# Moving a depthwise convolution later, in half tiles, with eight weight chunks multiplied unsplit in float32

## The diff under test

- The convolution's eight tiles go from chunks 32 to 45 to chunks 43, 45, ... 57, behind the attention's last softmax. Each tile is done in two halves of 33 tokens, with one product buffer of half the size, and its sum overwrites the input `c_near` in place.
- The eight chunks at those places (`PLAIN`) are not split: ACT and DVE do nothing for them, and PE multiplies them as they are, in plain float32 (`plain`, four matmuls), with an unsplit copy of the scaled input (`mix_plain`).
- The layer norm goes from chunks 46 to 58 to chunks 58 to 70, below the attention's projection, which now comes first for all four column blocks (`MIX_ORDER`); the mixing by the gates follows later.
- Two 8 KB regions become slots from chunk 7 on (the second only up to chunk 41, where the second half of the gates lies after it); the slot in the convolution's input region opens at chunk 71 instead of 46.

```diff
-MIX_ORDER = [(w, n, q) for pair in (0, 2) for w in range(2) for n in (pair, pair + 1) for q in range(2)]
+MIX_ORDER = [(w, n, q) for w in range(2) for n in range(DQ) for q in range(2)]
+PLAIN = (43, 45, 47, 49, 51, 53, 55, 57)
+HALVED = [c for c in range(N_CHUNKS) if c not in PLAIN]
+MIX_COPY_AT = 8
-CONV_AT = (32, 34, 36, 38, 41, 43, 44, 45)
-CONV_BIAS_AT = (39, 46)
+CONV_AT = (43, 45, 47, 49, 51, 53, 55, 57)
+CONV_BIAS_AT = (50, 59)
-LN_MEAN_AT = 46
-LN_SUB_AT = 49
-LN_VAR_AT = 50
-LN_ROOT_AT = 53
-LN_SPREAD_AT = 54
-LN_SCALE_AT = 57
-SILU_AT = 58
+LN_MEAN_AT = 58
+LN_SUB_AT = 61
+LN_VAR_AT = 61
+LN_ROOT_AT = 65
+LN_SPREAD_AT = 65
+LN_SCALE_AT = 68
+SILU_AT = 69
+C_HIGH_AT = 70
...
             + [(24, 78)]
-            + [(46, N_CHUNKS - 14)]
-            + [(C_OF["v", 0, DQ - 1], N_CHUNKS)]
-            + [(46, N_CHUNKS)]
+            + [(71, N_CHUNKS - 14)]
+            + [(V_END - 1, N_CHUNKS)] * 2
+            + [(V_END - 1, 41)]
             + [(47, N_CHUNKS)] * 3
...
-        conv_prod = [at(f"conv_prod{n}", [MIX, CONV_K], F32, o) for n, o in enumerate((r_gates[1], r_kv + 24 * KB))]
+        conv_prod = at("conv_prod", [MIX // 2, CONV_K], F32, r_rope_k)
-        conv = at("conv", [KC, MIX], F32, r_rope_k)
+        conv = c_near[:, :, 0:MIX]
...
             def split(c):
+                if c in PLAIN:
+                    return
...
-                dve.tensor_tensor(conv_prod[tile % 2][:, :, :], rows, taps, ALU.mult).then_inc(conv_multiplied, 1)
-                dve.tensor_reduce(conv[:, tile, :], conv_prod[tile % 2][:, :, :], AX.X, ALU.add).then_inc(conv_summed, 1)
+                for half in range(2):
+                    part = slice(MIX // 2 * half, MIX // 2 * half + MIX // 2)
+                    rows = bass.AP(near.tensor, near.offset + MIX // 2 * half,
+                                   [near.ap[0], [1, MIX // 2], [1, CONV_K]])
+                    if tile + half > 0:
+                        dve.wait_ge(conv_summed, 2 * tile + half)
+                    dve.tensor_tensor(conv_prod[:, :, :], rows, taps, ALU.mult).then_inc(conv_multiplied, 1)
+                    dve.wait_ge(conv_multiplied, 2 * tile + half + 1)
+                    dve.tensor_reduce(conv[:, tile, part], conv_prod[:, :, :], AX.X, ALU.add).then_inc(conv_summed, 1)
...
+            def plain(c, ps, k0, first, last):
+                pe.wait_ge(mix_copied, 1)
+                pe.wait_ge(chunk_loaded[RING_SLOT[c]], 16 * RING_TURN[c])
+                for kk in range(KQ):
+                    ins = pe.matmul(ps, mix_plain[:, k0 + kk, :], w_raw[RING_SLOT[c]][:, block_cols(kk)],
+                                    start=first and kk == 0, stop=last and kk == KQ - 1)
+                ins.then_inc(chunk_used, 1)
...
-                if i in (8, 10):
-                    mix((i - 8) // 2)
-                if i in (12, 14):
-                    m_lows((i - 12) // 2)
+                if i == 13:
+                    mix(0)
+                if i == 15:
+                    mix(1)
+                    m_lows(0)
```

More of the change, by code:

```diff
@@ L108 @@
 LOADS = {0: KQ, LAST_C: 2}
+PLAIN = (43, 45, 47, 49, 51, 53, 55, 57)
+HALVED = [c for c in range(N_CHUNKS) if c not in PLAIN]
+HIGH_AT = {c: n % N_HIGH for n, c in enumerate(HALVED)}
+HIGH_BEFORE = {c: HALVED[n - N_HIGH] for n, c in enumerate(HALVED) if n >= N_HIGH}
+PLAIN_END = PLAIN[-1] + 1
 COL = {}
@@ L232 @@
 KV_SLOT = NEAR_SLOT + 1
-PROD_SLOT = KV_SLOT + 1
-V_SLOT = PROD_SLOT + 1
+GATE_SLOT = KV_SLOT + 2
+V_SLOT = GATE_SLOT + 1
 K_SLOT = V_SLOT + 3
@@ L258 @@
 BIAS_FREE = max(c for c in range(MIX_C + 4 * DQ) if RING_SLOT[c] == BIAS_SLOT) + 1
+GATE_FREE = max(c for c in range(MIX_C) if RING_SLOT[c] == GATE_SLOT) + 1
 NEAR_FREE = max(c for c in range(N_CHUNKS) if RING_SLOT[c] == NEAR_SLOT) + 1
@@ L267, in pieces_done @@
 def pieces_done(c, kk=KQ - 1):
-    before = c + sum(KQ - 1 for b in PIECED if b < c)
+    before = sum(b < c for b in HALVED) + sum(KQ - 1 for b in PIECED if b < c)
     return before + (kk + 1 if c in PIECED else 1)
@@ L311, in build @@
         slot_at = ([r_ring + s * CHUNK * 4 for s in range(N_RING)] + [r_att, r_x, r_x, r_k, r_bias, r_cn]
[L312 removed]
+                   + [r_kv + 16 * KB, r_kv + 24 * KB, r_gates[1]] + [r_v, r_kt, r_att, r_k])
         w_raw = [at(f"w_raw{s}", [CHUNK], F32, o) for s, o in enumerate(slot_at)]
@@ L328, in build @@
         glu = at("glu", [2, CONV_CH], F32, r_x)
-        loc_sq = at("loc_sq", [KD, LOC], F32, r_k + 2 * KB)
+        loc_sq = at("loc_sq", [KD, LOC], F32, r_cn)
         q_sq = at("q_sq", [HEADS, HD], F32, r_att)
@@ L338, in build @@
         loc_high = at("loc_high", [KD, LOC], F32R, r_loc)
-        loc_x = at("loc_x", [KD, LOC], F32, r_cn)
-        loc_xg = at("loc_xg", [KD, LOC], F32, r_loc + KD * LOC * 4)
+        loc_x = at("loc_x", [KD, LOC], F32, r_k)
+        loc_xg = at("loc_xg", [KD, LOC], F32, r_v)
+        mix_plain = at("mix_plain", [KD, MIX], F32, r_cn + KC * LOC * 4)
         loc_low = at("loc_low", [KD, LOC], F32R, r_loc + KD * LOC * 4)
@@ L371, in build @@
         c_near = at("c_near", [KC, LOC], F32, r_cn)
-        conv = at("conv", [KC, MIX], F32, r_rope_k)
-        conv_tap = at("conv_tap", [KC, MIX], F32, r_rope_k + KC * MIX * 4)
+        conv = c_near[:, :, 0:MIX]
+        conv_tap = at("conv_tap", [KC, MIX], F32, r_rope_k)
         sq_junk = at("sq_junk", [1, WIDE], F32, r_gates[1] + 6 * KB)
@@ L460, in build @@
         loc_squared = sem("loc_squared")
+        mix_copied = sem("mix_copied")
         x_squared = sem("x_squared")
@@ L581, in load @@
                     sp.wait_ge(q_turned, 2)
-                elif s in (NEAR_SLOT, PROD_SLOT):
-                    sp.wait_ge(conv_summed, KC)
-                elif s == KV_SLOT:
+                elif s == NEAR_SLOT:
+                    sp.wait_ge(chunk_used, PLAIN_END)
+                    sp.wait_ge(c_low_ready, 2)
+                elif KV_SLOT <= s < V_SLOT:
                     sp.wait_ge(chunk_used, V_END)
@@ L751, in split @@
                     act.wait_ge(chunk_loaded[s], 16 * RING_TURN[c])
-                if c >= N_HIGH:
-                    act.wait_ge(chunk_used, c - N_HIGH + 1)
-                high = w_high[:, c % N_HIGH, :]
+                if c in HIGH_BEFORE:
+                    act.wait_ge(chunk_used, HIGH_BEFORE[c] + 1)
+                high = w_high[:, HIGH_AT[c], :]
                 if c not in PIECED:
@@ L777, in loc_squares, with mix_copy @@
                     act.activation(loc_sq[:, k, :], loc_x[:, k, :], ACT.Square).then_inc(loc_squared, 1)
+            def mix_copy():
+                act.wait_ge(loc_folded, 4)
+                act.activation(mix_plain[:, :, :], loc_xg[:, :, 0:MIX], ACT.Copy).then_inc(mix_copied, 1)
             def kv_high_of(k):
@@ L823, in conv_bias @@
                 for tile in range(4 * b, 4 * b + 4):
-                    act.wait_ge(conv_summed, tile + 1)
+                    act.wait_ge(conv_summed, 2 * tile + 2)
                     act.activation(conv[:, tile, :], conv[:, tile, :], ACT.Identity,
@@ L850, in c_store @@
                 if b == 0:
-                    act.wait_ge(loc_scaled, KQ)
+                    act.wait_ge(x_totalled, 1)
                 src = bank[C_BANK[b]][:, 0:4 * LOC].rearrange("p (i t) -> p i t", i=4)
@@ L900, in c_silu, with c_highs @@
                                    scale=col("ln_g", tile)).then_inc(c_swished, 1)
+            def c_highs():
                 act.wait_ge(c_swished, KC)
@@ L914, in _ @@
                     load_params()
+                if i == MIX_COPY_AT:
+                    mix_copy()
                 if i == BGLU_LOAD_AT:
@@ L935, in _ @@
                     if w == 1:
-                        act.wait_ge(conv_summed, KC)
+                        act.wait_ge(chunk_used, GATE_FREE)
                     act.dma_start(gates[w][0:MIX, :], b_in[GATE_G * WIDE + D * w:GATE_G * WIDE + D * w + D]
                                   .partition_broadcast(MIX)).then_inc(bgate_loaded, 16)
-                if i == LN_SUB_AT + 1:
+                if i == LN_SUB_AT:
                     dev_square()
@@ L985, in _ @@
                     act.dma_start(x_res[0:MIX, :], x_loc[0:MIX, :]).then_inc(xres_loaded, 16)
+                if MIX_C + i == SILU_AT:
+                    c_silu()
+                if MIX_C + i == C_HIGH_AT:
+                    c_highs()
                 if i in (1, 2, 4):
                     gate_sigmoid(N_GATE - 3 + (1, 2, 4).index(i))
-                if i in (12, 14):
-                    m_store((i - 12) // 2)
+                if i == 15:
+                    m_store(0)
             def h_squares(n):
@@ L1006, in _ @@
                 split(OUT_C + i)
-                if i in (4, 6):
-                    m_store(2 + (i - 4) // 2)
+                if i in (1, 4, 6):
+                    m_store(1 + (1, 4, 6).index(i))
                 if i in (10, 12):
@@ L1108, in split @@
             def split(c):
+                if c in PLAIN:
+                    return
```

(66 more changed lines are left out.)

6 lines of the change are left out of this document (2 added, 4 removed).

## The program it belongs to

```python
z = h @ W_in + b_in          # h = RMSNorm(x); columns [q | k | v | GLU 2*1024 | gates 2*2048]
A = attention(q, k, v) @ W_attn_o                      # 8 query heads, 4 kv heads
c = u * sigmoid(ug)                                    # GLU, (512, 1024)
c = depthwise_conv(c, w[31]) + bias                    # 31 taps along the tokens, per channel
C = silu(layernorm(c)) @ W_conv_o
x = x + (sigmoid(g_A) * A + sigmoid(g_C) * C) @ W_out
x = x + W_down(silu(dwconv3(h2 @ W_gate)) * (h2 @ W_val))
y = RMSNorm_final(x)                                   # all float32
```

## Baseline

| | before |
|---|---|
| median of 3 runs | 828.45 us (828.36 to 829.93) |
| profiled execution, its own time | 828.56 us |
| its span, slowest core / all cores | 826.8 us / 801.7 to 826.8 us |
| PE busy | 721.2 us (87%) |
| DVE busy | 676.6 us (82%) |
| ACT busy | 546.1 us (66%) |
| DMA moved | 248.99 MB, mean 301 GB/s |

### Its profile

One profiled execution on the slowest core, in us unless ns is written; L12 is line 12 of the kernel. 1 busy time (PEld: TensorE's weight loads), 2 busy tenths in 40 slices (PEclk: granted clock), 3 DMA queues, 4 the chain that ended last, 5 costly groups with the idle time before them and its releaser, 6 DMA issues.

```text
span 826.8 us, 8123 instructions; the slowest of 8 cores (801.7 to 826.8 us)
## 1 busy us (share of the span) xinstructions
PE 721.2 (87%) x3060; PEld 479.9 (58%) x3060; DVE 676.6 (82%) x573; ACT 546.1 (66%) x544; POOL 67.1 (8%) x54
## 2 busy tenths in 40 slices
PE   5899999999767899999999999886878787777776
PEld 4788876665444565566565666554555555554553
DVE  4876376877999987978888999887887878788886
ACT  4554555666674579765779867666676667666666
POOL 2552200500000010000020000000000000000000
PEclk9888888789799899999999999999999999999998
DMA  8999267998478799999999999999999999999992
GB/s 233 293 328 296 88 195 245 314 344 277 159 251 259 235 326 344 346 340 326 345 342 333 337 337 342 343 333 341 341 342 340 331 344 342 344 321 346 333 337 76
DMA packets 36605, 248.99 MB, mean 301 GB/s; under 512 B 4333, under 2 KB 5167, under 8 KB 6959
## 3 DMA queue, kind: packets, MB, share of 16 engines
q1 hardware_dynamic: 35314, 244.60, 88.5%
q10 hardware_dynamic: 1252, 3.87, 1.7%
HBM read 247.93 MB, written 0.52 MB: 301 GB/s over the span
## 4 chain that ended last, share of the span: by engine, by line
PE 40%; DMA 26%; issue 13%; DVE 13%; ACT 6%; SPq 1%; POOL 0%; ACTq 0%; POOLq 0%
DMA w_raw<-w_up_dram 17%; PE bank L1496 8%; PE bank L1497 8%; PE bank L1498 8%; DVE w_low L1113 7%; DMA w_raw<-w_down_dram 4%; ACT w_high L757 4%; PE bank L1522 4%; PE bank L1523 4%; PE bank L1524 4%; DMA g_fin<-g_final_dram 3%; DVE conv L1203 2%; DVE conv_prod L1199 2%; DMA w_raw<-w_in_dram 2%; PE bank L1507 1%
## 5 line engine op out<-in xcount | busy, mean ns | idle before, releaser
L1113 DVE TENSOR_TENSOR w_low<-w_raw,w_high 128x2048 fp32r<-128x2048 f32 x225 | 513.3, 2291 | 108.6 <-ACT w_high L757 107.2
L757 ACT ACTIVATE w_high<-w_raw 128x2048 fp32r<-128x2048 f32 x225 | 427.7, 1912 | 150.7 <-DMA w_raw<-w_up_dram 55.5
L1496 PE MATMUL bank<-w_high,loc_high 128*66 128x512 f32 (+1 forms) x224 | 96.1, 429 | 9.3 <-DVE w_low L1113 9.3
L1507 PE MATMUL bank<-w_high,u_pair 128*128 128x512 f32 x168 | 70.7, 421 | 29.4 <-DVE w_low L1113 28.9
L1497 PE MATMUL bank<-w_low,loc_high 128*66 128x512 f32 (+1 forms) x224 | 94.2, 421 | 0.0
L1498 PE MATMUL bank<-w_high,loc_low 128*66 128x512 f32 (+1 forms) x224 | 93.7, 418 | 0.0
L1507 PE MATMUL bank<-w_high,h_pair 128*128 128x512 f32 x176 | 72.6, 413 | 23.3 <-DVE w_low L1113 23.1
L1496 PE MATMUL bank<-w_high,h_high 128*66 128x512 f32 x176 | 70.3, 399 | 10.2 <-DVE w_low L1113 9.8
L1508 PE MATMUL bank<-w_low,h_pair 128*128 128x512 f32 x176 | 69.4, 394 | 0.0
L1498 PE MATMUL bank<-w_high,h_low 128*66 128x512 f32 x176 | 69.3, 394 | 0.0
L1497 PE MATMUL bank<-w_low,h_high 128*66 128x512 f32 x176 | 69.2, 393 | 0.0
(11 more groups left out here) (202 smaller groups left out, 888.7 us busy)
## 6 DMA issues: line engine op xcount, KB each, us to landing
w_raw<-w_up_dram SPq DMA_DIRECT2D x88, 1024.0 KB, 33.1
w_raw<-w_in_dram SPq DMA_DIRECT2D x63, 1024.0 KB, 9.9
w_raw<-w_down_dram SPq DMA_DIRECT2D x43, 1024.0 KB, 33.8
w_raw<-w_out_dram SPq DMA_DIRECT2D x16, 1024.0 KB, 22.6
w_raw<-w_attn_o_dram SPq DMA_DIRECT2D x8, 1024.0 KB, 20.4
w_raw<-w_conv_o_dram SPq DMA_DIRECT2D x8, 1024.0 KB, 20.5
kv_x<-xt_all_dram SPq DMA_DIRECT2D x3, 1024.0 KB, 16.8
gates<-b_in_dram ACTq DMA_DIRECT2D x2, 528.0 KB
```

Of the source, the lines that this page charges most:

```text
L757: act.activation(high, w_raw[s][:, :], ACT.Copy).then_inc(high_split, 1)
L1113: dve.tensor_tensor(low[:, :], raw[:, :], high, ALU.subtract).then_inc(low_split, 1)
L1496: pe.matmul(ps, high[:, k0 + kk, :], wh, start=start, stop=False)
L1507: pe.matmul(ps, both, w_high[:, c % N_HIGH, part], start=first and kk == 0, stop=False)
```

## Expected

Loads set the time from 286 us on; between 186 and 286 us DVE, freeing the ring's slots, did. 28 - 8 - 2 = 18 us gained, 828.5 - 18 = 810.5 us; 802 to 822 in 8 of 10 cases.

## Measured

Change in run time: -2.6%.

| | before | after |
|---|---|---|
| median | 828.59 us (828.36 to 829.93, 4 runs) | 808.26 us (805.89 to 809.64, 4 runs) |
| ratio | | 0.9742, 95% interval 0.9717 to 0.9767 |
| profiled span, slowest core | 826.8 us (core 4) | 806.2 us (core 6) |
| profiled span, mean of the cores | 814.5 us | 800.5 us |
| granted clock, by core | 0.945 to 0.981 | 0.841 to 0.902 |

What follows compares the result with a forecast made beforehand.

Steps and rivals of the forecast that it cites:

- The limit of 28 us: Between 186 and 286 us: DMA share 0.72, so 28 us of loads lost, the most that is to be had.
- DVE's account: Chunks 43 to 57: DVE about 56 us against 46 us of loads; free slots absorb most of the 10 us.
- PE's unsplit chunk at 3.4 us: Chunks 43 to 57: four plain products of 0.86 us, 3.4 us a chunk against 2.8 us split; 5 us more for eight.
- 8 us of the 28 stay: Chunks 32 to 43: PE's attention work and a 0.89 clock add about 0.7 us a chunk, so 8 us remain lost.
- Some 2 us: Later layer norm and mixing: they may add some 2 us.
- the sum: Whole kernel: 28 - 8 - 2 = 18 us gained, 828.5 - 18 = 810.5 us.
- The way to a slower kernel: PE at half clock in plain stretch, layer norm and mixing fill ring: 28 us lost again plus 5, 833 us; slower 0.07.

## Review

### Why the prediction was right, and where it was not

**The main cause.** Before, the loads of the weights stood still for about 30 us in all between chunks 40 and 70, since their ring of slots was full and slots came free only as DVE, busy for 92.56 of 100 us between 186 and 286 us, got through splits and convolution together. The change halves what they lose, from 31.8 to 14.9 us as the mean of the cores (to 7.2 us when the same kernel ran on another chip at full clock; this second comparison is called the repeat below), and everything behind runs at the pace of the loads, so the kernel ends earlier by that much less what is given back. It takes both parts. With the convolution moved but all chunks split, the kernel was at 0.9944 of the time before, since the stall moved along: 20.5 us were lost between chunks 70 and 95. With the eight chunks unsplit but the convolution left in the attention stretch, it was at 0.9959, with 31.2 us lost at the old place. Together they gave 0.9742 and, in the repeat, 0.9704, much more than the two parts' 0.6% and 0.4% added. That the unsplit chunks help through DVE and not through ACT, which they spare a copy each, is read from the busy times (36.69 us of DVE and 24.50 us of ACT in 40 us of the all-split run's stall); no run separated the two. The two extra ring slots are a smaller matter: without them the ratio was 0.9774.

**The limit of 28 us was sound.** The prediction took the idle DMA share of 186 to 286 us, 28 us, as the most that is to be had. Between chunks 40 and 70 the loads won 16.9 us, and 24.6 us in the repeat. Behind chunk 95 before and after need 408.2 and 409.0 us for the same loads. It is the limit of this one stall: from 66 to 146 us the share of the slowest core before was only 0.61 to 0.70 as well, which the prediction did not take up.

**DVE's account held.** The prediction reckoned 56 us of DVE work against 46 us of loads in chunks 43 to 57 and let the free slots take the difference. At full clock a pair of these chunks took 7.15 us, which is DVE's split and tile (2.28 + 4.88 us), against 6.2 us of loads, and yet the DMA share is 1.00 from 246 to 286 us with DVE busy for 39.48 of 40 us: the slots did take it. The half tiles cost 2.4 us more than whole ones (39.0 instead of 36.6 us), which the prediction had not counted. It also had PE's unsplit chunk at 3.4 us, where it took 3.6 us at full clock; neither shows in the time.

**Two terms were too small.** "8 us of the 28 stay" was put down to PE's attention work and its clock in chunks 32 to 43; 14.9 us stayed in the profile of the changed kernel. The place was right: as the mean of the cores 10.6 of them were lost before 60 MiB had landed, at 238.5 us, which is just when PE comes to the first unsplit chunk (235.3 to 243.8 us by core). The clock was lower than the 0.89 that the prediction took over from the kernel before: 0.82 to 0.91 by core. Within that profile the four cores at 0.90 to 0.91 needed 106.4 us for the loads from 45 to 75 MiB and the four at 0.82 to 0.86 needed 109.0, and the repeat at clock 1.00 lost 7.2 us. So about half of what stayed goes with the clock, and that half is PE's. The other half is not, or hardly: at full clock, leaving out a third of PE's products in these chunks saved 1.6 to 3.0 us. What holds the remaining 4 to 6 us was not tried. "Some 2 us" for the later layer norm and mixing was 5.1 us (1.9 to 7.0 us lost between chunks 70 and 95), and at least half of that stall is PE's work: with a third of the products left out in chunks 58 to 71 it was 3.8 us instead of the repeat's 7.9.

**Why the sum came out near all the same.** Forecast were 18 us and 810.5 us, measured 20.3 us and 808.26 us, and that this is so near owes something to luck. By what the loads won and gave back, 31.8 - 14.9 - 5.1, its sum would have been 11.8 us. As the mean of the cores the span fell by 14.0 us: 16.9 us won, 5.1 us given back, 2.2 us in small changes elsewhere. The slowest core fell by 20.6 us, because the slowest core before was one of two that had been granted 0.81 from 29 to 188 us. These two had 45 MiB after 191.2 us in the mean, the six cores at full clock after 176.0 to 184.6 us. The metric takes the slowest core, and the sum was made with that core's rows, but nothing in it foresaw that the disadvantage would go: 6.3 us of the 20.6 lie ahead of chunk 40. How they divide between the clock and the two early slots (without these, 45 MiB came 1.5 to 2.4 us later at full clock) is not shown. The other way round, the changed kernel had the lower clock in all four runs of this comparison. In the repeat, with both kernels at 0.94 to 0.99 by core, the mean span of the cores fell by 22.4 us (814.0 to 791.6 us, over the runs in the ratio). So the first comparison held two disadvantages that nearly cancelled: the two late cores of the kernel before, and the lower clock of the changed one. The way to a slower kernel, with PE at half clock, did not come: no core of the changed kernel was at that level for more than 23 us of its whole span.

### What to carry to other kernels

- Where one queue of loads sets the pace, look for the stretch in which its DMA share falls. The idle time there is the whole prize of a change in that stretch, and here it was won by taking work off the engine that frees the slots. Work moved away must be paid for where it arrives: either part of this change alone brought about half a per cent, both together 2.6 to 3%.
- A chunk in plain float32 cost PE 3.6 us at full clock (3.7 at 0.81) instead of 2.8 (3.1), and spared DVE 2.28 us and ACT 1.9 us; here that was a good exchange where DVE had something else to do, and worth 0.4% where it had not.
- Follow the landed bytes of a queue in both traces. It says at once where time was won and where it was given back, and it takes out what the cores' different starts add.

### What the runs showed of the hardware

- The granted clock has a level of 0.812 (0.812 x 2.4 = 1.95 GHz) beside 1.0 and 0.5. In the first profile of the changed kernel all eight cores were at it for 391 to 647 us in total; in its repeat on another chip, same program, none was at it at all, and the mean clocks were 0.983 to 0.993 instead of 0.841 to 0.902. In the kernel before only cores 4 and 5 were, for 156 us. Whether the chip decides this, its state at the time, or the changed kernel's denser work together with either, these runs do not show. Between chunks 40 and 70 the run at the lower level lost 7.7 us more of loads (14.9 against 7.2), while from chunk 95 on it made no difference (409.0 and 408.5 us), as there the loads set the pace at either clock.
- The Trainium skill, page "TensorE: Matmul & The Clock Gate", section "Seeing it yourself", tells of a peak-current limit that takes a whole die to 13/16 of the clock. The level agrees: 0.812. That it takes the whole die does not agree with the profile before, in which two of die 1's four cores were at 0.812 and the other two were not; and the same kernel ran on another chip with all cores busy and without it.
- PE's busy time mixes its work with its clock: between 186 and 286 us it was 99.83 of 100 us at clock 0.82 and 91.77 at clock 1.00, for 364 and 365 matmul records. The idle time of an engine can hide in its clock.
